# Sixty-four experts in 28 steps of four seats instead of 30

## What was changed

`expert_steps` is called for 28 steps; the steps of three experts that hold a rank of two seats and two of one become nine instead of five, ranks 1 to 8 have three seats (before 1 to 12), ranks 9 to 31 two (before 13 to 35), ranks 32 to 57 one (before 36 to 57). Rank 0 keeps four seats. 112 seats instead of 120 follow from it.

```diff
-def expert_steps(count, of_three, of_one, wide_ranks=12, last_two=35):
+def expert_steps(count, of_three, of_one, wide_ranks=8, last_two=31):
...
-STEPS = expert_steps(30, (4, 10, 25, 28, 29), 26)
+STEPS = expert_steps(28, (3, 4, 8, 11, 15, 19, 23, 26, 27), 24)
```

## The computation

```python
def moe(x, router_w, router_b, w1, w3, w2, ws1, ws3, ws2):
    s = jax.nn.sigmoid((xt @ router_w).astype(jnp.float32))
    sb = s + router_b.astype(jnp.float32)
    ...                                   # the best 4 of 8 groups, then the best 8 experts
    w = w / jnp.sum(w, -1, keepdims=True) * ROUTED_SCALE
    gates = ...                           # (tokens, 64), zero where an expert isn't chosen
    def block(args):
        xb, gb = args
        h = jax.nn.silu(jnp.einsum("nd,edf->nef", xb, w1)) * jnp.einsum("nd,edf->nef", xb, w3)
        return jnp.einsum("nef,efd->nd", h * gb[..., None], w2)
    ...
    shared = (jax.nn.silu(xt @ ws1) * (xt @ ws3)) @ ws2
    return (y.reshape(N, D) + shared).reshape(B, T, D)
```

## Where the time went without the edit

| | |
|---|---|
| time, median of three | 1800.11 us |
| the profiled execution: its time, its span | 1798.22 us, 1796.4 us |
| TensorE busy | 1734.4 us (97%) |
| read from memory | 519.52 MB, 290 GB/s over the span |
| steps of four seats | 30 in each layer |

### Profiler output for the unedited kernel

How to read it: one execution, slowest core, us unless ns; L and a number is a source line. 1 busy time by engine, 2 the same in 40 slices (tenths; PEclk the granted TensorE clock), 3 DMA queues, 4 the chain that set the end, 5 groups by cost and what they waited for, 6 DMA issues and landing times.

```text
span 1796.4 us, 27288 instructions
## 1 busy us (share of the span) xinstructions
PE 1734.4 (97%) x10880; PEld 951.8 (53%) x10881; DVE 627.7 (35%) x1575; ACT 372.5 (21%) x659; POOL 0.3 (0%) x5
## 2 busy tenths in 40 slices
PE   8999999999999899999899999999999998999997
PEld 6555778855434444444375557787544443444442
DVE  4953422153422222222368444121544222222223
ACT  2022521021111111111220244100211111111111
POOL 0000000000000000000000000000000000000000
PEclk9999999999999999999999999999999999999999
DMA  8432263667999999999845233536579999999995
GB/s 275 166 133 102 96 214 113 244 250 269 397 418 417 419 419 418 418 417 414 322 158 181 100 119 116 188 141 257 234 280 396 418 418 418 418 419 417 411 418 203
DMA packets 121638, 522.37 MB, mean 291 GB/s; under 512 B 9572, under 2 KB 28132, under 8 KB 74024
## 3 DMA queue, kind: packets, MB, share of 16 engines
q1 hardware_dynamic: 121512, 520.60, 73.4%
HBM read 519.52 MB, written 1.05 MB: 290 GB/s over the span
## 4 chain that ended last, share of the span: by engine, by line
PE 87%; DMA 6%; DVE 3%; ACT 1%; SPq 1%; issue 1%; DVEq 0%; ACTq 0%
PE ps L1112 21%; PE ps L688 18%; PE ps L696 15%; PE ps L1121 11%; PE ps L1091 6%; PE ps L1157 6%; DMA arena<-in_moe_w_dram 3%; DMA arena<-in_w_in_dram 2%; DMA x<-in_moe_w_dram 1%; PE ps L1070 1%; PE ps L1036 1%; PE ps L990 1%; PE ps L1138 1%; PE ps L822 1%; PE ps L834 1%
## 5 line engine op out<-in xcount | busy, mean ns | idle before, releaser
L1112 PE MATMUL ps<-arena,wide 128*32 128x512 f32 x2592 | 408.6, 592 | 0.0
L688 PE MATMUL ps<-wide,arena 128*128 128x256 f32 x1152 | 258.4, 385 | 6.9 <-DMA arena<-in_w_in_dram 5.5
L688 PEld LDWEIGHTS ps<-wide,arena 128*128 128x128 f32 x1152 | 220.4, 193 | 38.9 <-issue 4.1
L1121 PE MATMUL ps<-arena,PT 128*32 128x512 f32 x1296 | 225.1, 609 | 13.5 <-DMA arena<-in_moe_w_dram 12.4
L1112 PEld LDWEIGHTS ps<-arena,wide 128*32 128x32 f32 x2592 | 114.9, 110 | 199.6 <-issue 199.4
L1960 DVE SCALAR_TENSOR_TENSOR y_slots<-ps,slot_gate,y_slots 128x512 fp32r<-128x512 f32 x118 | 88.6, 751 | 267.9 <-ACT y_slots L1447 267.9
L696 PE MATMUL ps<-arena,wide 128*128 128x512 f32 (+1 forms) x384 | 155.6, 561 | 0.0
L1112 PE MATMUL ps<-norm,wide 128*32 128x512 f32 x608 | 154.8, 592 | 0.0
L1447 ACT ACTIVATE y_slots<-ps,slot_gate 128x512 fp32r<-128x512 f32 x118 | 81.3, 689 | 311.7 <-PE ps L1121 311.7
L1157 PE MATMUL ps<-y_slots,pickT 128*128 128x512 f32 x472 | 139.6, 417 | 4.6 <-DVE y_slots L1960 4.6
L1112 PE MATMUL ps<-wide 128*32 128x512 f32 x640 | 140.7, 592 | 0.0
(11 more groups left out here) (277 smaller groups left out, 1671.9 us busy)
## 6 DMA issues: line engine op xcount, KB each, us to landing
arena<-in_moe_w_dram SPq DMA_DIRECT2D x258, 1024.0 KB, 14.3
norm<-in_moe_w_dram SPq DMA_DIRECT2D x44, 1024.0 KB, 13.4
wide<-in_moe_w_dram SPq DMA_DIRECT2D x40, 1024.0 KB, 12.0
arena<-in_w_in_dram SPq DMA_DIRECT2D x16, 2048.0 KB, 8.1
third<-in_w_in_dram SPq DMA_DIRECT2D x12, 2048.0 KB, 8.9
x<-in_moe_w_dram SPq DMA_DIRECT2D x22, 1024.0 KB, 19.3
half_slot<-in_moe_w_dram SPq DMA_DIRECT2D x40, 512.0 KB, 16.9
arena<-in_w_in_dram SPq DMA_DIRECT2D x8, 1024.0 KB, 10.0
```

The costliest lines, as they stand in the source:

```text
L688: last = pe.matmul(out[:, i * T:(i + 1) * T], w[:, k, c * P:(c + 1) * P], act[:, k, :], start=(k == 0), stop=(k == kc - 1))
L1112: last = pe.matmul(ps[i * SEAT:(i + 1) * SEAT, 6, :], xg[:, p // BATCH % 2, k, s:s + SEAT], w13[:, k, :, :], start=(k == 0), stop=(k == KD ...
L1121: last = pe.matmul(ps[rows, bank, :], hT[:, p % 2, j, rows], w_down[v % E_SLOTS][j][:, h * BANK:(h + 1) * BANK], start=(j == 0), stop=(j = ...
```

## Forecast, written ahead of the run

The prediction took full DMA engines, with TensorE busy too, to bound the expert stage. Of 61.4 us removed nearly all returns as waits; 5 us of lag per layer, 10 us in all, goes: from 1800.1 to 1790 us, range 1782 to 1803.

## Timing with the edit

| | before | after |
|---|---|---|
| time, median | 1799.35 us (6 runs) | 1791.68 us (6 runs, 1789.35 to 1793.06) |
| profiled execution: its time, its span | 1798.22 us, 1796.4 us | 1793.06 us, 1791.3 us |
| TensorE busy | 1734.4 us | 1692.4 us |
| read from memory | 519.52 MB | 519.52 MB |

What follows compares the result with a forecast made beforehand.

Steps and rivals of the forecast that it cites:

- The two removed steps come back as waits: Expert stage: of 61.4 us of TensorE removed over both layers, nearly all returns as waits of products for weights.
- the four extra steps of three experts: Expert stage: the waits for weights were expected at these steps, two of them adjacent at steps 3 and 4.
- The lag behind the loads: Layer end: last up products ran 4 to 8 us later than weights required; its going gains 5 us per layer.
- The rival with further rounds: Ranks with more tokens than seats run further rounds; one or two give about 1840 us; chance 0.18.

## Review

### Why the prediction came out right, and where it didn't

**The main cause.** The expert stage is held by two limits that lie close together: 30 steps of TensorE (441.8 us from the first up products, the `step_up` of a step, to the last) and the stream of weights (about 449 us with the large steps, those of three experts, at these places). With seven eighths of one of the three weight matrices left out of nearly all loads, so that bytes don't limit, 28 steps instead of 30 are worth 59.6 us (1714.4 against 1774.0 us), nearly all of the 61.4 us of four steps. With all bytes they were worth 7.7 us, as the stage could only fall from 450.9 to 449.1 us in layer 1 and from 451.2 to 448.2 us in layer 2, to where the stream holds it.

**The two removed steps come back as waits.** The prediction had 61.4 us of TensorE removed and nearly all of it returned as waits for weights. Right: of 30.7 us in layer 1, 29 us came back. 18.7 us are longer waits (7.2 before, 25.9 after). The other 10 us are products at TensorE's lower clock behind these waits, which the prediction didn't have: the mean granted clock went from 0.993 to 0.978, 16 down products behind a wait took 3.64 us instead of 1.85, and over both layers TensorE was busy only 42.0 us less where 61.4 us of steps were gone. It should change little in the total, as where the stream sets the pace a slower product only shortens the next wait, but no run isolates that. The waits of the kernel before were 14.6 us over both layers and not the 12.4 us that the prediction read from one row of the page; the row has one of three groups of tiles.

**Where the waits stand.** It expected them at the four extra steps of three experts, above all at the adjacent pair 3 and 4. In the main right: in layer 1 TensorE waited for the down weights of steps 4, 5, 8, 9, 11, 12, 16 and 20, 4.0 and 2.4 us of it at steps 4 and 5. So every large step from 3 to 19 has a wait one step behind it, with the loads that it releases standing ahead of that step's down weights. The large step 23 has none, as the step behind it holds one expert, and the last two release no loads.

**The lag behind the loads (the step that failed).** The prediction held that the last up products of a layer ran 4 to 8 us later than their weights required, and took its gain from "With DMA alone setting the pace that lag goes", 5 us in each layer. That isn't what happened: DMA did not set the pace at the end. In the changed kernel the last up products of layer 1 begin at 874.45 us and the stream falls to a share of 0.68 between 870 and 880 us; before it was 874.23 us and 0.64. The last wait for weights ends at 778.6 us, and from there TensorE sets the pace. Up products made twice in step 25, 13.7 us of added work, cost 13 us: TensorE is on the path to the end.

What was gained instead shows as a fuller stream: 415 and 416 GB/s over 430 us of the two layers, before 413, which is worth 2 and 3 us, and the stages were 1.8 and 3.0 us shorter. The likely reason is that TensorE held the stream back less. In a kernel paced by TensorE a step of two experts frees 6.29 MB in 15.36 us, which feeds the stream at 410 GB/s, while it can run at 420. Before, the last wait of layer 1 ended at 627.4 us and TensorE set the pace for the 247 us up to its last up products; in the changed kernel that run is 96 us long, from 778.6 us. From 640 to 860 us TensorE was busy for 220.0 us and the stream ran at 417 GB/s before, for 209.2 us and at 419 GB/s after. That this is the whole of the gain is argued from these rates and not isolated by a run, and to that extent the cause of the gain stays open. Up products made twice in step 10 point the same way: they opened a hole (213 GB/s for 10 us), and the time rose by 6.3 us. The stages of the profiled pair give 4.7 us of the 7.7 us between the medians. That pair is 5.2 us apart itself; the rest wasn't placed.

**The size.** 10 us were forecast and 7.7 us measured (4.9 to 10.4 by the interval). The size was near for another reason than the one given, which is luck. How little the reason holds is seen from the places of the large steps: with two of the nine moved from 23 and 26 to 22 and 25, the kernel took 1804.3 us, 12.6 us more than the changed kernel, at the same bytes and the same number of steps. The prediction, which counted only bytes and steps, would have given 1790 us for that kernel too.

**The rival with further rounds** (an expert with more tokens than its seats) didn't come about: the products of such a round don't occur in the trace of the changed kernel.

### What to carry to other kernels

When an engine and the DMA stream are within a few per cent of each other, work taken from the engine is worth only the distance to the second limit; measure that distance by leaving out bytes, once with and once without the change. A layer here ends a fixed run of engine work behind the last wait for data, so the order of large and small steps near the end matters (12.6 us for two of them), and it is worth trying by itself. Look at what a step frees at once: the loads it releases can stand in the queue ahead of the small one that the next step needs, as where down weights issued behind six other loads landed 21 us after their issue.

### What the runs showed of the hardware

The stream held 420 GB/s for seven slices of 44.8 us on end on one core, nearly all with loads of 1 MB. Where no load was issued for 23 us it fell to 213 GB/s for 10 us. Around a wait of about 4.5 us the granted clock of TensorE was 0.56 (in the 5 us stretch of the wait) and 0.76 (in the next), and 64 up products behind such a wait took up to 7.8 us instead of 6.87.
